# Residual turned on VectorE instead of TensorE, five more feed-forward units as [hi|lo] pairs, four modulation foldings six units later

## The chip, the cores and the metric

One core of one Trainium2 chip runs the whole kernel. The metric is the device time of one execution in microseconds (us); it is given as the median of three runs. Five engines work side by side and meet at semaphores: TensorE (PE, matrix products), VectorE (DVE), ScalarE (ACT), GpSimd (POOL) and SyncE (SP, which issues the loads).

## What is computed

Two transformer blocks in float32 on a sequence of 256 tokens with 1024 channels. The change touches only the feed-forward of each block (`D_FF` is 2816, and both causal convolutions have width 3):

```python
h2 = rmsnorm(x, g)                       # the first block: also * (1 + scale2) + shift2
a, g = split(h2 @ w_up, 2)
a = causal_dwconv3(a, conv_w, conv_b)
x = x + gate2 * ((gelu(a) * g) @ w_down) # the first block
x = x + (silu(a) * g) @ w_down           # the second block; this x is the output
```

`scale2`, `shift2` and `gate2` are slices of the modulation `silu(c) @ w_ada + b_ada`.

## The kernel before

All weights stream through the core in 131 units of 1 MB (128 partitions x 2048). A unit is loaded by SP into one of four `raw` slots; ACT rounds it to `whi` (fp32r, 1.9 us); DVE subtracts to get the rest, `wlo` (`split_low`, 2.3 us); PE multiplies with both. Activations are split the same way, so that each product is whi*hi + whi*lo + wlo*hi. ACT and DVE work three units ahead of PE (`AHEAD`), and a unit may only be rounded and split when PE is through with the unit four earlier (`gemm_done`). PE's wait for `raw_done` says that `wlo` is made.

**A feed-forward** (`ffn(f)`, f = 0 or 1) is 33 units. Its 2816 hidden channels go in 11 steps j = 0 to 10 of 256 channels, each with an `a` unit and a `g` unit of `w_up` and a `d` unit of `w_down`. The order on PE is a0 g0 a1 g1 d0 a2, then g2 d1 a3, g3 d2 a4, ..., and last g10 d9 d10. Every engine's program is written as a loop over these slots c = 0 to 32: in each slot ACT and DVE prepare unit c + 3, and beside it in a `g` slot they do the convolution of step j (`pad_a`, `convolve`), in a `d` slot the gate of step j + 1 (`activate`, `gate_low`, `gate_it`, `round_product`). In the second feed-forward `h` has not been divided by its norm: DVE multiplies `a` by the row factor `spread_r`, and POOL multiplies the activated `fg` by it.

**Two forms of an up unit.** The plain form (`channels`, L1763) is 48 products of 256 columns, whi*hi, whi*lo and wlo*hi for 8 row tiles and 2 channel tiles, into one PSUM bank. The paired form (`paired_channels`, L1798 and L1805) puts hi and lo side by side: 16 products of 512 columns with whi and 16 of 256 with wlo, into two banks. Its upper halves have to be added afterwards: ACT copies them out (`a_low`, `g_low`) and DVE adds (L1503, L1552). Each step's two `a` banks are the next step's too, and so are the two `g` banks. So PE may start `g` of step j + 1 only when DVE has finished the gate product of step j (`glu_done`, L1555), and `a` of step j + 1 only when DVE has `fa` of step j (`a_ready`, L1507). `FIRST_PAIRED = (4, 2)` makes units paired from j = 4 on in the first and j = 2 on in the second feed-forward. The first one's j = 0 and 1 have a wide form of their own.

**The residual.** The second feed-forward sums its output in banks 4 to 7 with tokens on partitions, while the residual `x` has channels on partitions. In slot 2 (a1) PE turns `x` with 16 transposes into banks 4 to 7 (L2245), ACT copies them to `x_rows`, and d0 waits for that (`rows_ready`) before it overwrites these banks. At the end DVE adds the banks to `x_rows` and SP stores it.

**Foldings.** The modulation is made on DVE: 24 pieces of `w_ada` are multiplied by silu(c) and summed (`fold_ada`, L1068, two instructions of 128x1024 for a piece). `build_plan` says behind which unit a piece stands; pieces 10 and above pass through the same `raw` slots. Pieces 20 to 23 make `gate2`, which is first used behind the first feed-forward.

Of the kernel before, what the change touches and what calls it, by code (L numbers as in the profile page):

```python
# [52 lines left out]
def build_plan():  # L53
# [15 lines left out]
    after.update({FFN1 + at: (a,) for a, at in enumerate((9, 12, 15, 18), 20)})  # L69
# [171 lines left out]
def two_blocks(nc, t, out):  # L241
    ctx = ExitStack()
    with ctx:
# [90 lines left out]
        def paired(f, j):  # L334
            return j >= FIRST_PAIRED[f]

# [191 lines left out]
        def _(act):  # L528
# [339 lines left out]
            def ffn(f):  # L868
# [3 lines left out]
                def pad_a(c, j, b, it=0):  # L872

                    if paired(f, j):
                        act.wait_ge(gemm_done, it * BODY + (w0 + c + 1))
                        act.wait_ge(sem(f"a_ready{f}"), it * STEPS + j)
                        copy(a_low[:, :, :], half_of(PAIRED_A[f], 1)).then_inc(sem(A_LOW[f]), 1)
                        return
# [17 lines left out]
                def gate_low(j, it=0):  # L896
                    if paired(f, j):
                        act.wait_ge(gemm_done, it * BODY + (w0 + 3 * j + 1))
                        act.wait_ge(sem(f"glu_done{f}"), it * STEPS + j)
                        copy(g_low[:, :, :], half_of(PAIRED_G[f], 1)).then_inc(sem(f"g_low{f}"), 1)  # L900
# [13 lines left out]
                def slot(c, kind, j, it=0):  # L914
# [124 lines left out]
        def _(dve):  # L1039
# [433 lines left out]
            def ffn(f):  # L1473
# [19 lines left out]
                def convolve(j, b, it=0):  # L1493
# [5 lines left out]
                    if paired(f, j):  # L1499
                        first = FIRST_PAIRED[f]  # L1500
                        inner = fa[:, b, :, 2:S + 2]
                        dve.wait_ge(sem(A_LOW[f]), it * STEPS + (j + 1 - first))
                        ins = V.tensor_tensor(inner, half_of(PAIRED_A[f], 0), a_low[:, :, :], ALU.add)  # L1503
# [31 lines left out]
                def gate_it(c, j, b, it=0):  # L1535
# [13 lines left out]
                    elif paired(f, j):  # L1549
                        n = it * STEPS + (j + 1 - FIRST_PAIRED[f])  # L1550
                        dve.wait_ge(sem(f"g_low{f}"), n)
                        V.tensor_tensor(pair(fp[:, b, :]), half_of(PAIRED_G[f], 0), g_low[:, :, :], ALU.add)\  # L1552
# [860 lines left out]
```

## Time and profile before

| | us |
|---|---|
| Median of 3 runs | 800.76 (800.58 to 800.98) |
| The profiled execution | 800.36 |
| Span of the profile | 798.5 |
| PE busy | 788.4 (99%) |
| DVE busy | 637.5 (80%) |
| ACT busy | 445.1 (56%) |
| First feed-forward, PE | from 199.3 to 385.4 |
| Second feed-forward, PE | from 610.3 to 795.9 |

The times count from the start of the span; what lies outside of it is 800.36 - 798.5 = 1.86 us. The granted clock of PE is at its full level in every slice of the span. A busy share is an average: whether an engine with 80% holds up another is told only by the order of its instructions at one place, with what each waits for, and so most of the rows below are from time lines. In a time line a row has the start, the length, the engine and line, and in brackets how long the engine sat idle before it and for whom. PE's products overlap (a product of 512 columns is listed with 0.39 us and the next one starts 0.23 us later), so PE's pace is read from the starts.

### The profile page before, as it was taken

Reading aid. Unit: us, or ns where it says so; the run is one execution under the profiler, and the core shown is the slowest. Engines: PE = TensorE matmul, PEld = TensorE weight load, DVE = VectorE, ACT = ScalarE, POOL = GpSimd, SP = SyncE. Lnnn points to the kernel's source line nnn. Section 1 sums busy time; section 2 is a strip of 40 time slices with the busy share of each in tenths; the row PEclk is TensorE's granted clock in tenths of the full one; section 3 lists DMA queues with packets and bytes.
Section 4 is the critical chain, followed back from the end, with each engine's and each line's share of the span. In section 5 each row is a group of like instructions: output and inputs, shape, how many; then the busy total and the mean of one; then the engine's idle time right before and its main releaser. Section 6 shows DMA issues by size and latency. Waiting matters only on the chain.

```text
span 798.5 us, 11719 instructions
## 1 busy us (share of the span) xinstructions
PE 788.4 (99%) x4648; PEld 692.1 (87%) x4648; DVE 637.5 (80%) x943; ACT 445.1 (56%) x613; POOL 32.1 (4%) x32
## 2 busy tenths in 40 slices
PE   7899999999999999999999999999999999999998
PEld 7899778889999888888888887888899988888887
DVE  4998999997888997776887898755877777777775
ACT  7848677636556345454876655654436545545451
POOL 2000000000000000000000000000000121111210
PEclk9999999999999999999999999999999999999999
DMA  9997948964636875554354746544544555465411
GB/s 354 418 419 259 355 165 310 391 242 159 215 137 237 318 258 210 207 201 169 125 192 158 263 158 243 180 158 163 206 137 137 207 212 204 158 210 212 167 44 53
DMA packets 25909, 171.96 MB, mean 215 GB/s; under 512 B 2944, under 2 KB 3456, under 8 KB 5888
## 3 DMA queue, kind: packets, MB, share of 16 engines
q1 hardware_dynamic: 25712, 171.21, 58.2%
q8 instruction: 37, 0.61, 0.3%
q14 instruction: 16, 0.13, 0.0%
q10 hardware_dynamic: 144, 0.01, 0.0%
HBM read 170.16 MB, written 1.05 MB: 214 GB/s over the span
## 4 chain that ended last, share of the span: by engine, by line
PE 92%; DVE 5%; ACT 1%; DMA 1%; issue 1%; SPq 0%
PE ps L1763 57%; PE ps L1798 18%; PE ps L1805 9%; PE ps L1859 1%; DVE wlo L1102 1%; PE ps L2039 1%; DMA raw<-in_w_mem_kv 1%; PE ps L2072 1%; PE ps L2010 1%; PE ps L2011 1%; DVE wlo L1097 1%; ACT whi L530 1%; DVE side_x L1068 0%; PE ps L2154 0%; PE ps L2019 0%
## 5 line engine op out<-in xcount | busy, mean ns | idle before, releaser
L1102 DVE TENSOR_TENSOR wlo<-raw,whi 128x2048 fp32r<-128x2048 f32 (+1 forms) x130 | 287.2, 2215 | 62.2 <-ACT whi L530 57.8
L530 ACT ACTIVATE whi<-raw 128x2048 fp32r<-128x2048 f32 (+2 forms) x144 | 251.2, 1756 | 100.2 <-PE ps L1798 42.5
L1763 PE MATMUL ps<-whi,h_two 128*128 128x512 f32 x352 | 110.7, 396 | 0.0
L1763 PE MATMUL ps<-h_two,whi 128*128 128x256 f32 x544 | 99.5, 285 | 1.8 <-DVE wlo L1097 1.6
L1763 PEld LDWEIGHTS ps<-h_two,whi 128*128 128x128 f32 x544 | 84.7, 191 | 2.8 <-DVE wlo L1097 1.8
L1798 PE MATMUL ps<-h_two,whi 128*128 128x512 f32 x336 | 80.4, 390 | 0.0
L1763 PE MATMUL ps<-h_two,wlo 128*128 128x256 f32 x272 | 76.9, 283 | 0.0
L1763 PEld LDWEIGHTS ps<-whi,h_two 128*128 128x128 f32 x352 | 64.8, 188 | 13.3 <-issue 0.7
L1798 PEld LDWEIGHTS ps<-h_two,whi 128*128 128x128 f32 x336 | 62.1, 188 | 12.3
L1763 PE MATMUL ps<-whi,fhi 128*128 128x512 f32 (+1 forms) x178 | 69.0, 388 | 0.0
L1763 PE MATMUL ps<-whi,flo 128*128 128x512 f32 (+1 forms) x178 | 68.9, 387 | 0.0
L1763 PE MATMUL ps<-wlo,fhi 128*128 128x512 f32 (+1 forms) x178 | 68.8, 387 | 0.0
L1763 PE MATMUL ps<-wlo,h_two 128*128 128x512 f32 x176 | 68.7, 390 | 0.0
L1798 PE MATMUL ps<-g_two,whi 128*128 128x512 f32 x288 | 68.5, 390 | 0.0
L1798 PEld LDWEIGHTS ps<-g_two,whi 128*128 128x128 f32 x288 | 53.5, 188 | 10.7
L513 POOL TENSOR_TENSOR fg<-fg,spread_r 128x512 f32<-128x512 f32 x11 | 27.3, 2480 | 740.9 <-ACT fg L530 740.9
L530 ACT ACTIVATE fhi<-fp 128x512 fp32r<-128x512 f32 x22 | 13.9, 632 | 68.7 <-DVE fp L1555 50.1
L1763 PEld LDWEIGHTS ps<-h_two,wlo 128*128 128x128 f32 x272 | 52.1, 191 | 0.0
L1805 PEld LDWEIGHTS ps<-h_two,wlo 128*128 128x128 f32 x336 | 42.3, 191 | 1.8 <-issue 0.7
L1805 PE MATMUL ps<-h_two,wlo 128*128 128x256 f32 x336 | 43.2, 283 | 0.0
L1763 PE MATMUL ps<-whi,yhi 128*128 128x512 f32 (+1 forms) x112 | 40.5, 362 | 0.7 <-DVE wlo L1097 0.7
L1763 PE MATMUL ps<-whi,ylo 128*128 128x512 f32 (+1 forms) x112 | 40.2, 359 | 0.0
(272 smaller groups left out, 1358.8 us busy)
## 6 DMA issues: line engine op xcount, KB each, us to landing
raw<-in_w_up SPq DMA_DIRECT2D x44, 1024.0 KB, 4.8
raw<-in_w_in SPq DMA_DIRECT2D x43, 1024.0 KB, 4.8
raw<-in_w_down SPq DMA_DIRECT2D x22, 1024.0 KB, 4.8
raw<-in_w_ada SPq DMA_DIRECT2D x14, 1024.0 KB, 5.2
raw<-in_branches SPq DMA_DIRECT2D x10, 1024.0 KB, 4.9
raw<-in_w_out SPq DMA_DIRECT2D x4, 1024.0 KB, 7.0
raw<-in_w_o SPq DMA_DIRECT2D x4, 1024.0 KB, 4.8
raw<-in_w_mem_kv SPq DMA_DIRECT2D x3, 1024.0 KB, 11.0
```

Source lines behind the costliest of these rows:

```text
L513: nc.gpsimd.tensor_tensor(fg[:, b, :].rearrange("p (a b) -> p a b", a=2), fg[:, b, :].rearrange("p (a b) -> p a b", a=2), spread_r[:, :].u ...
L530: return nc.scalar.activation(dst, src, func, **kw)
L1097: V.tensor_tensor(wlo[:, w % SPLIT, 0:c], raw[:, slot, 0:c], f32(whi[:, w % SPLIT, 0:c]), ALU.subtract).then_inc(sem("half_lo"), 1)
L1102: V.tensor_tensor(wlo[:, w % SPLIT, c:UNIT], raw[:, slot, c:UNIT], f32(whi[:, w % SPLIT, c:UNIT]), ALU.subtract).then_inc(raw_done, 1)
L1763: ins = mm(out_, l, r, start=start and i == 0, stop=stop and i == 2, **kw)
L1798: ins = mm(ps[:, b, :], wt(whi, w, kt, P * i, P, 256), two[:, :, kt, :], start=start and kt == 0, stop=stop and kt == KT - 1, skip_group_c ...
L1805: ins = mm(ps[:, b, S:2 * S], wt(wlo, w, kt, P * i, P, 256), two[:, 0, kt, :], start=start and kt == 0, stop=stop and kt == KT - 1, skip_g ...
L1859: ins = mm(ps[:, b, S * i:S * i + S], wt(w_, w, kt, P * i, P, 256), a_[:, kt, :], start=kt == 0 and i == 0 and n == 0, stop=kt == KT - 1 a ...
L2010: mm(ps[:, b, 0:first], q[:, 0:P], k[:, 0:first], start=True, stop=True)
L2011: ins = mm(ps[:, b, first:first + 256], q[:, P:2 * P], k[:, 0:256], start=True, stop=True)
L2039: ins = nc.tensor.transpose(ps[:, b, dst:dst + P], probs[:, m, src:src + P], ident[:, :])
L2072: mm(o, v[:, 0, :], pt[:, m, 0:256], start=True, stop=False)
```

## The change

The diff, cut to its core. After the tables its pieces are, in this order: a piece of ACT's slot 2 of the second feed-forward, the new function on DVE, its call in DVE's slot behind `split_low`, PE's up unit, and PE's down unit.

```diff
-    after.update({FFN1 + at: (a,) for a, at in enumerate((9, 12, 15, 18), 20)})
+    after.update({FFN1 + at: (a,) for a, at in enumerate((15, 18, 21, 24), 20)})
...
+ROW_TURNS = 32
-FIRST_PAIRED = (4, 2)
-PAIRED_A, PAIRED_G = ((0, 1), (0, 1)), ((2, 3), (2, 3))
+FIRST_PAIRED = {"a": (3, 1), "g": (3, 0)}
+PAIRED_BANKS = {"a": ((2, 3), (0, 1)), "g": ((0, 1), (2, 3))}
+EARLY_BANKS = {("g", 0): (4, 5), ("a", 1): (6, 7)}
...
-                    if f == 1 and c == 2:
-                        act.wait_ge(sem("turned_in"), 9)
-                        for tt in range(NT):
-                            copy(x_rows[:, tt, :], ps[:, 4 + 2 * tt:6 + 2 * tt, :].rearrange("p a b -> p (a b)"))\
-                                .then_inc(sem("rows_ready"), 1)
...
+                def turn_residual(n):
+                    tt, a, b = n // 16, n // 4 % 4, n % 4
+                    if n == 0:
+                        dve.wait_ge(sem("turned_in"), 8)
+                        dve.wait_ge(sem("x5_ready"), 4)
+                    rows = x_rows[32 * b:32 * b + 32, tt, :].rearrange("p (k c) -> p k c", k=KT)[:, :, 32 * a:32 * a + 32]
+                    V.transpose(rows, x[32 * a:32 * a + 32, :, P * tt + 32 * b:P * tt + 32 * b + 32]).then_inc(sem("rows_ready"), 1)
...
+                    if f and kind == "a":
+                        for n in range(4 * max(j - 2, 0), min(4 * max(j - 1, 0), ROW_TURNS)):
+                            turn_residual(n)
...
+                        if f and j < 2:
+                            pe.wait_ge(sem("x5_ready"), 4)
-                        pe.wait_ge(sem("x5_ready"), 4)
-                        for tt in range(NT):
-                            for k in range(KT):
-                                at = P * (k % 4)
-                                ins = nc.tensor.transpose(ps[:, 4 + 2 * tt + k // 4, at:at + P], x[:, k, P * tt:P * tt + P],
-                                                          ident[:, :])
-                        ins.then_inc(sem("turned_in"), 1)
...
-                    if f and j == 0:
-                        pe.wait_ge(sem("rows_ready"), 2 * NT + 4)
+                        if f and j == 0 and tt == 1:
+                            pe.wait_ge(sem("a_ready1"), 2)
```

So five units change from the plain to the paired form: a3 and g3 of the first feed-forward, g0, a1 and g1 of the second. g0 and a1 of the second take banks 4 to 7, which d0 needs for its sums: d0's second half waits until DVE has taken a1 out of banks 6 and 7. The residual is turned by 32 VectorE transposes, each of 32 partitions x 8 tiles x 32 columns, four of them in each `a` slot from a2 to a9. Pieces 20 to 23 are folded in slots 12, 15, 18 and 21 in place of 6, 9, 12 and 15.

DVE, second feed-forward, from the gate of step 1 to the convolution of step 2 (`fp`: the gate product, `flo`: its rest, `fa`: padded input of the convolution). Before:

```order
L1557 TENSOR_TENSOR fp<-fg,ps 128x512 [waits gate_scaled,gemm_done,act_done1]
L1560 TENSOR_TENSOR flo<-fp,fhi 128x512 [waits fhi_ready1]
L1102 TENSOR_TENSOR wlo<-raw,whi 128x2048 [waits gemm_done,hi_ready] x2
L1498 COPY cw<-vec 128x8 [waits act_done1]
L1503 TENSOR_TENSOR fa<-ps,a_low 128x2x256 [waits a_low1]
L1507 TENSOR_TENSOR fa<-fa,spread_r 128x2x256 [waits a_summed]
```

and with the change:

```order
L1553 TENSOR_TENSOR fp<-ps,g_low 128x512 [waits gate_scaled,g_low1,gemm_done,act_done1]
L1556 TENSOR_TENSOR fp<-fp,fg 128x512 [waits g_summed1]
L1561 TENSOR_TENSOR flo<-fp,fhi 128x512 [waits fhi_ready1]
L1103 TENSOR_TENSOR wlo<-raw,whi 128x2048 [waits gemm_done,hi_ready]
L1571 STREAM_TRANSPOSE x_rows<-x 32x8x32 [waits x5_ready,turned_in]
L1571 STREAM_TRANSPOSE x_rows<-x 32x8x32 x3
L1103 TENSOR_TENSOR wlo<-raw,whi 128x2048 [waits gemm_done,hi_ready]
L1499 COPY cw<-vec 128x8 [waits act_done1]
L1504 TENSOR_TENSOR fa<-ps,a_low 128x2x256 [waits a_low1]
L1508 TENSOR_TENSOR fa<-fa,spread_r 128x2x256 [waits a_summed]
```

Four transposes stand between the two splits, and the gate of step 1 has an addition more; steps 3 to 9 have the four transposes at the same place.

PE, second feed-forward, from the end of g0 to the start of a1. Before:

```order
L1763 MATMUL ps<-g_two,whi 128x256 x2
L1763 MATMUL ps<-g_two,wlo 128x256
L1919 MATMUL ps<-ident,rstd 128x128 [waits ffn2_rstd]
L1919 MATMUL ps<-ident,rstd 128x128
L2245 MATMUL ps<-ident,x 128x128 [waits x5_ready]
L2245 MATMUL ps<-ident,x 128x128 x15
L1763 MATMUL ps<-g_two,whi 128x256 [waits raw_done]
```

and with the change (g0, the two broadcasts, a1, g1):

```order
L1818 MATMUL ps<-g_two,wlo 128x256 [waits x5_ready,raw_done]
L1818 MATMUL ps<-g_two,wlo 128x256 x15
L1811 MATMUL ps<-g_two,whi 128x512 x16
L1932 MATMUL ps<-ident,rstd 128x128 [waits ffn2_rstd]
L1932 MATMUL ps<-ident,rstd 128x128
L1811 MATMUL ps<-g_two,whi 128x512 [waits x5_ready,raw_done]
L1811 MATMUL ps<-g_two,whi 128x512 x15
L1818 MATMUL ps<-g_two,wlo 128x256 x16
L1818 MATMUL ps<-g_two,wlo 128x256 [waits x5_ready,raw_done,spread_r_ready]
```

The 16 transposes are gone from PE, and each up unit is two runs of 16.

DVE, first feed-forward, slots 5 to 7 (the splits for g3 and d2 and the convolution of step 2). Before:

```order
L1102 TENSOR_TENSOR wlo<-raw,whi 128x2048 [waits gemm_done,hi_ready] x2
L1068 ISA raw,small<-raw,cs,vec 128x1024 [waits raw_landed1]
L1068 ISA small 128x1
L1068 ISA raw,small<-raw,cs,vec 128x1024
L1068 ISA small 128x1
L1498 COPY cw<-vec 128x8 [waits act_done0]
```

and with the change:

```order
L1103 TENSOR_TENSOR wlo<-raw,whi 128x2048 [waits gemm_done,hi_ready] x2
L1499 COPY cw<-vec 128x8 [waits act_done0]
L1526 TENSOR_SCALAR fc<-fa,cw 128x256 [waits conv_step0,a_ready0]
L1526 TENSOR_SCALAR fc<-fa,cw 128x256
L1530 SCALAR_TENSOR_TENSOR fc<-fa,cw,fc 128x256 [waits conv_step0] x4
```

The folding of piece 20 is gone from here; it stands in slot 12 now.

## Rows read from the trace of the kernel before

**Rows 1.** The page: busy time and share of the span
```profile
PE 788.4 (99%) x4648; PEld 692.1 (87%) x4648; DVE 637.5 (80%) x943; ACT 445.1 (56%) x613; POOL 32.1 (4%) x32
```

**Rows 2.** PE's time line, first feed-forward, first products of a3, a4, d3, a5
```profile
245.90 0.40 PE L1763 MATMUL ps<-h_two,whi 128*128 128x256 f32 x2
...
262.88 0.39 PE L1798 MATMUL ps<-h_two,whi 128*128 128x512 f32 x1
...
274.00 0.39 PE L1763 MATMUL ps<-whi,fhi 128*128 128x512 f32 x1
...
279.44 0.39 PE L1798 MATMUL ps<-h_two,whi 128*128 128x512 f32 x1
```

**Rows 3.** PE, second feed-forward: g0, broadcasts, transposes, a1, d0, a2, d10
```profile
616.45 0.48 PE L1763 MATMUL ps<-g_two,whi 128*128 128x256 f32 x2
...
622.29 0.38 PE L1919 MATMUL ps<-ident,rstd 128*128 128x128 f32 x2
622.50 0.38 PE L2245 MATMUL ps<-ident,x 128*128 128x128 f32 x2
...
624.17 0.48 PE L1763 MATMUL ps<-g_two,whi 128*128 128x256 f32 x2
...
635.75 0.40 PE L1763 MATMUL ps<-whi,fhi 128*128 128x512 f32 x1
...
641.22 0.39 PE L1798 MATMUL ps<-g_two,whi 128*128 128x512 f32 x1
...
790.20 0.39 PE L1763 MATMUL ps<-whi,fhi 128*128 128x512 f32 x1
```

**Rows 4.** DVE's time line, first feed-forward: the folding of piece 20, gate of step 2
```profile
245.02 1.28 DVE L1068 CUSTOM_DVE_ANT_0 raw<-raw,cs,vec 128x1024 f32<-128x1024 f32 x1
...
247.43 0.17 DVE L1498 COPY cw<-vec 128x8 f32<-128x8 f32 x1
...
252.15 0.68 DVE L1557 TENSOR_TENSOR fp<-fg,ps 128x512 f32<-128x512 f32 x1
```

**Rows 5.** DVE's time line, second feed-forward, steps 0 to 3
```profile
629.80 0.69 DVE L1557 TENSOR_TENSOR fp<-fg,ps 128x512 f32<-128x512 f32 x1 [1.28 <-POOL fg L513]
...
643.61 0.69 DVE L1557 TENSOR_TENSOR fp<-fg,ps 128x512 f32<-128x512 f32 x1 [1.28 <-POOL fg L513]
...
646.80 4.49 DVE L1102 TENSOR_TENSOR wlo<-raw,whi 128x2048 fp32r<-128x2048 f32 x2 [1.11 <-ACT whi L530]
...
658.61 0.69 DVE L1552 TENSOR_TENSOR fp<-ps,g_low 128x512 f32<-128x512 f32 x1 [1.35 <-POOL fg L513]
...
662.53 2.29 DVE L1102 TENSOR_TENSOR wlo<-raw,whi 128x2048 fp32r<-128x2048 f32 x1 [1.11 <-ACT whi L530]
665.53 2.29 DVE L1102 TENSOR_TENSOR wlo<-raw,whi 128x2048 fp32r<-128x2048 f32 x1 [0.71 <-ACT whi L530]
667.74 0.17 DVE L1498 COPY cw<-vec 128x8 f32<-128x8 f32 x1
...
675.13 0.69 DVE L1552 TENSOR_TENSOR fp<-ps,g_low 128x512 f32<-128x512 f32 x1 [1.35 <-POOL fg L513]
```

**Rows 6.** ACT's time line, second feed-forward, slot 2
```profile
631.05 1.92 ACT L530 ACTIVATE x_rows<-ps 128x1024 f32<-128x1024 f32 x2
```

**Rows 7.** DVE's time line, the last two gates and the last rest
```profile
774.46 0.69 DVE L1552 TENSOR_TENSOR fp<-ps,g_low 128x512 f32<-128x512 f32 x1 [1.35 <-POOL fg L513]
...
786.66 0.69 DVE L1552 TENSOR_TENSOR fp<-ps,g_low 128x512 f32<-128x512 f32 x1 [2.23 <-POOL fg L513]
...
788.77 0.69 DVE L1560 TENSOR_TENSOR flo<-fp,fhi 128x512 fp32r<-128x512 f32 x1 [0.70 <-ACT fhi L530]
```

**Rows 8.** DVE's time line at 222 us: three instructions of 256 elements in a row
```profile
222.53 1.27 DVE L1577 SCALAR_TENSOR_TENSOR tmp<-x,small,spread_r 128x256 f32<-128x256 f32 x3
```

**Rows 9.** Groups by form, DVE: count | busy us, mean ns | idle before
```profile
L1319 DVE TENSOR_SCALAR probs<-probs,small 128x256 f32<-128x256 f32 x24 | 7.9, 349 | 0.1
```

**Rows 10.** DVE's time line at 609.83 us: two dependent additions of 256 elements
```profile
609.83 0.88 DVE L1124 TENSOR_TENSOR proj<-proj 128x256 f32<-128x256 f32 x2
```

More of the change, by code:

```diff
@@ L332, in gate_pair, with paired, paired_banks @@
             return p // 2, slice(512 * (p % 2), 512 * (p % 2) + 512)
-        def paired(f, j):
-            return j >= FIRST_PAIRED[f]
+        def paired(f, kind, j):
+            return j >= FIRST_PAIRED[kind][f]
+        def paired_banks(f, kind, j):
+            return EARLY_BANKS.get((kind, j), PAIRED_BANKS[kind][f]) if f else PAIRED_BANKS[kind][f]
         def half_of(banks, low):
@@ L872, in pad_a @@
                 def pad_a(c, j, b, it=0):
-                    if paired(f, j):
+                    if paired(f, "a", j):
                         act.wait_ge(gemm_done, it * BODY + (w0 + c + 1))
                         act.wait_ge(sem(f"a_ready{f}"), it * STEPS + j)
-                        copy(a_low[:, :, :], half_of(PAIRED_A[f], 1)).then_inc(sem(A_LOW[f]), 1)
+                        copy(a_low[:, :, :], half_of(paired_banks(f, "a", j), 1)).then_inc(sem(A_LOW[f]), 1)
                         return
@@ L896, in gate_low @@
                 def gate_low(j, it=0):
[L897 to L900, printed above, removed]
+                    if paired(f, "g", j):
+                        act.wait_ge(gemm_done, it * BODY + (w0 + (3 * j if j else 1) + 1))
+                        if j:
+                            act.wait_ge(sem(f"glu_done{f}"), it * STEPS + j)
+                        copy(g_low[:, :, :], half_of(paired_banks(f, "g", j), 1)).then_inc(sem(f"g_low{f}"), 1)
                 def activate(j, b, it=0):
@@ L1498, in convolve @@
                     V.tensor_copy(cw[:, b, :, :], table[:, :, bass.ds(it * 2 * STEPS + 2 * j, 2)]).then_inc(conv_step, 1)
-                    if paired(f, j):
-                        first = FIRST_PAIRED[f]
+                    if paired(f, "a", j):
+                        first = FIRST_PAIRED["a"][f]
                         inner = fa[:, b, :, 2:S + 2]
                         dve.wait_ge(sem(A_LOW[f]), it * STEPS + (j + 1 - first))
-                        ins = V.tensor_tensor(inner, half_of(PAIRED_A[f], 0), a_low[:, :, :], ALU.add)
+                        ins = V.tensor_tensor(inner, half_of(paired_banks(f, "a", j), 0), a_low[:, :, :], ALU.add)
                         if f:
@@ L1548, in gate_it @@
                         ins.then_inc(sem("glu_done0"), 1)
-                    elif paired(f, j):
-                        n = it * STEPS + (j + 1 - FIRST_PAIRED[f])
+                    elif paired(f, "g", j):
+                        n = it * STEPS + (j + 1 - FIRST_PAIRED["g"][f])
                         dve.wait_ge(sem(f"g_low{f}"), n)
-                        V.tensor_tensor(pair(fp[:, b, :]), half_of(PAIRED_G[f], 0), g_low[:, :, :], ALU.add)\
+                        V.tensor_tensor(pair(fp[:, b, :]), half_of(paired_banks(f, "g", j), 0), g_low[:, :, :], ALU.add)\
                             .then_inc(sem(f"g_summed{f}"), 1)
@@ L2220, in up @@
                         return
-                    if paired(f, j):
-                        pe.wait_ge(sem(f"a_ready{f}" if kind == "a" else f"glu_done{f}"), it * STEPS + j)
-                        paired_channels(w, PAIRED_A[f] if kind == "a" else PAIRED_G[f], (h_two, g_two)[f], kind == "g")
+                    if paired(f, kind, j):
+                        if f and j < 2:
+                            pe.wait_ge(sem("x5_ready"), 4)
+                        else:
+                            pe.wait_ge(sem(f"a_ready{f}" if kind == "a" else f"glu_done{f}"), it * STEPS + j)
+                        paired_channels(w, paired_banks(f, kind, j), (h_two, g_two)[f], kind == "g")
+                        if f and c == 1:
+                            broadcast("ffn2")
+                        if f and c == 2:
+                            pe.wait_ge(sem("spread_r_ready"), 2)
                         return
```

8 lines of the change are left out of this document (2 added, 6 removed).

## Prediction

> **What bounds the kernel now.** I read the busy shares first. PE is busy for 99% of the span, DVE for 80% [rows 1]. I then read PE's time line unit by unit: in both feed-forwards each unit starts when the one before has issued its last product, and a step of three units takes 279.44 - 262.88 = 16.56 us [rows 2]. So every product taken off PE is worth its time, as long as the other engines still deliver. Whether they do is not told by DVE's 80%: DVE works in order, and part of its idle time is delay inside a ring of waits that it can't use. So the third view is DVE's time line in the second feed-forward.
>
> There the ring goes from one gate (the first instruction of `fp`) to the next. From the gate at 658.61 the product is made, ACT rounds it to `fhi`, ACT then rounds the weights of the `a` slot, and DVE splits them at 662.53, for which it sat idle: 3.92 us. The next split follows at 665.53 after an idle 0.71, the convolution part begins at 667.74 (2.21 for a split), and the next gate comes at 675.13, after the convolution, another split, ACT's activation and POOL's product: 7.39 [rows 5]. The ring without the idle 0.71 is 3.92 + 2.21 + 2.21 + 7.39 = 15.73 us. It runs at 16.5 only because PE does. The same trace shows it running free: from the gate at 643.61 to the one at 658.61 the two splits stand back to back (646.80, 4.49 for both) and the round is 15.00. The gate at 643.61 is the plain one, whose way to the split is 646.80 - 643.61 = 3.19, 0.73 shorter, and 15.73 - 0.73 = 15.00 [rows 5]. So per step the second feed-forward has 16.56 - 15.73 = 0.83 us to spare on DVE's ring, not the 3.9 us that DVE is idle.
>
> **PE's part.** First feed-forward: the step with plain a3 and g3 takes 262.88 - 245.90 = 16.98, the paired one 16.56 [rows 2]: 0.42 saved. Second: from g0's first product at 616.45 to d0 at 635.75 are 19.30. In it the 16 transposes take 624.17 - 622.50 = 1.67 and the broadcasts 0.21 [rows 3]. Three paired units at 11.12 / 2 [rows 2] and the broadcasts are 16.89. That is 2.41 saved, so d0 could start at 633.34. If all else hid, the change would be worth 0.42 + 2.41 = 2.83 us.
>
> **First feed-forward, DVE and ACT.** Each paired unit adds a copy on ACT and an addition on DVE. The new wait that comes near is g3's: paired, it waits for the gate of step 2, which ended at 252.15 + 0.68 = 252.83 [rows 4], while g3 would start about 245.90 + 5.54 = 251.44. The folding ahead of it (245.02 to 247.43, 2.41) [rows 4] leaves this place, so the gate ends about 250.4, 1.0 us early. Had it stayed, PE would wait 1.4. The foldings return in slots 12 to 21. The step from 262.88 to 279.44 has one in slot 12 already, at PE's full pace [rows 2], and this feed-forward has no POOL in its ring. The pieces give `gate2` about 50 us before its first use. I cost all this at nothing; behind it PE would be late by what a gate is late.
>
> **Second feed-forward, the start.** ACT loses the two copies that take 1.92 [rows 6], but they were beside PE's work. The gate of step 0 at 629.80 waits for POOL and does not move. It becomes a paired gate, so the split of slot 3 starts 3.92 later, at 633.72 (before, the copies held up ACT's rounding there), and gate 1 stands at 629.80 + 3.92 + 2.21 + 7.39 = 643.32, against 643.61 before [rows 5]. d0 has a new wait: its second half needs a1 out of banks 6 and 7. DVE is through with that two instructions behind the split, about 633.72 + 2.21 + 1.5 = 637.4. PE is there at 633.34 + (641.22 - 635.75) / 2 = 636.1 [rows 3], so PE stands for 1.3 us. Behind it on PE stand a2 and all the rest.
>
> **The transposes.** Four of them stand in every ring from gate 1 to gate 9, that is in eight rounds, between the two splits. Their time T comes out of the 0.83 and then lengthens the step. No row shows a transpose on DVE. Each has 256 elements for a partition. From below: an instruction with one source from SBUF and 256 elements is listed with 0.349 [rows 9]; 0.08 of a listed length overlaps the next one, so 0.27. In the middle, three with two tensor sources took 1.27, a spacing of 0.40 [rows 8]. From above, of two dependent additions of that size the second ended 0.88 after the first began, a spacing of 0.46 [rows 10]. A transpose has one source but moves each element through a rearrangement, so I take the middle of the ends, 0.36, T = 1.44. Nothing excludes a price beyond both ends; the rivals have those. A gain from them is excluded: they only add work to DVE.
>
> The trace has TensorE's side of this trade: 16 full 128x128 blocks in 1.67, 0.10 each [rows 3]. The Trainium skill (VectorE: DVE Perf Modes, The three transpose paths) gives 390 ns for a bf16 128x128 transpose on TensorE and 311 ns on VectorE, and its Rules for kernel authors call VectorE the fastest for 32x32 blocks; by that the move would pay. The row disagrees for TensorE in a stream. At the page's 0.311 for each instruction, an estimate, T would be 1.24 and the sum below +3.5, 803.9 us.
>
> **The sum.** Gate 9 stands at 643.32 + 8 x (15.73 + T) = 769.16 + 8T. The last unit d10 needs the rest `flo` of gate 10. Before, gate 10 came 786.66 - 774.46 = 12.20 after gate 9 (no second split in that round), and `flo` was ready 788.77 + 0.69 - 786.66 = 2.80 later, at 789.46, 0.74 before d10 started at 790.20 [rows 3, 7]. So d10 starts at 769.16 + 8T + 15.00 = 784.16 + 8T, less the 0.42 of the first feed-forward. Against 790.20 this is 8T - 6.46: with T = 1.44, +5.1 us. PE's own saving does not appear, since PE is no longer what is late: it stands before each g unit from about g3 on for 15.73 + 1.44 - 16.56 = 0.6 us, and longest before d10, whose cover of 0.74 is gone. The wait in d0 is swallowed as well. From the profiled execution's 800.36 (the span of 798.5 and 1.86 around it) the sum is 805.4. The median is 0.40 above that execution; I put half of this on top: **805.6 us**. With 0.27 for a transpose it is +2.2, 802.6; with 0.46, +8.3, 808.7.
>
> **Rivals.** (A) Faster: DVE's ring is never late. The place is the wait of each g unit for the last gate in steps 3 to 10. For it speaks that DVE is idle for a fifth of the time [rows 1] and that a gate is done some 3.3 us before its g unit starts (658.61 + 1.41 against about 663.3). Against it: this lead is refilled by only 0.83 a step. It decides at 8T = 4.96, a transpose of 0.155 us. Then the time is 800.36 - 2.83 + 1.3 = 798.8 (797.5 if d0 does not wait either). (B) A float32 transpose takes two passes. Then it costs as much as 512 elements, about 0.61, T = 2.44, and the sum is +13.1, 813.4. For it: nothing shows that the data path turns 4-byte elements at full pace. (C) Between: a transpose of 0.16 to 0.25 gives -1.5 to +1.6 us, about 800.5. (D) The change does what it says on PE, and that part can't fail by itself: the products are counted.
>
> **How the numbers follow.** The forecast, a ring-bound second half with a transpose of 0.27 to 0.46, gets 0.70. (A) gets 0.14, since a ring read off two rounds may hold slack that I don't see. (B), with all above 0.5, gets 0.08, (C) 0.08. A measurement of this kernel tells 0.2%, 1.6 us, from no change. Faster by more: 0.13; within: 0.08; slower: 0.79. The range leaves out (A), and reaches from the upper part of (C) to the lower part of (B): 801.0 to 812.0.
>
> **What would show it.** In the profile after: PE idle before the low run of g units, waiting for DVE's gate product, from about step 3, 0.6 us each; a wait of about 1.3 us in the middle of d0; one of 2 to 3 us before d10; DVE's gates 17.2 us apart from step 2 to 9; no idle time of DVE between the two splits of a step; d0's first product 2.8 us earlier than before; the first feed-forward's step of a3 and g3 at 16.6. The forecast is wrong if the transposes are listed with under 0.2 us each, if gates stay 16.56 apart, or if the rounding of the `a` slot does not follow `fhi` any more.

## The result, and the profile after

The changed kernel takes 811.82 us (median of 4 executions, 810.02 to 811.98) where the kernel before took 800.87 beside it (800.58 to 801.18). The ratio is 1.0132, with a 95% interval from 1.0114 to 1.0149: 10.95 us slower, where 4.8 had been forecast. The profiled execution took 811.76, its span is 810.0, against 798.5 before. Of the executions of the experiments below, two fell far off the others of their kernel, 1584.84 us with no transposes and 863.41 with three, and are left out of the times and ratios given there.

The page of the kernel after, its busy line:

```profile
PE 789.1 (97%) x4552; PEld 687.0 (85%) x4552; DVE 654.8 (81%) x980; ACT 444.4 (55%) x615; POOL 32.1 (4%) x32
```

PE has 96 instructions fewer than in [rows 1] and is busy for a smaller share: it waits now. Its busy time has not become shorter (789.1 against 788.4): a part of it is slower products at the end, of which more below, and a part is the end of the last product ahead of each wait, which no next one overlaps any more. DVE has grown by 17.3 us.

DVE's time line in the second feed-forward, which answers to [rows 5] (columns: start, us, engine, line, operation, output and inputs, count, idle time before and its releaser):

```profile
629.72 0.69 DVE L1553 TENSOR_TENSOR fp<-ps,g_low 128x512 f32<-128x512 f32 x1 [1.35 <-POOL fg L518]
...
643.24 0.69 DVE L1553 TENSOR_TENSOR fp<-ps,g_low 128x512 f32<-128x512 f32 x1 [1.35 <-POOL fg L518]
...
660.83 0.69 DVE L1553 TENSOR_TENSOR fp<-ps,g_low 128x512 f32<-128x512 f32 x1 [1.34 <-POOL fg L518]
...
664.75 2.29 DVE L1103 TENSOR_TENSOR wlo<-raw,whi 128x2048 fp32r<-128x2048 f32 x1 [1.11 <-ACT whi L535]
667.07 1.83 DVE L1571 STREAM_TRANSPOSE x_rows<-x 32x256 f32<-32x256 f32 x4
668.94 2.29 DVE L1103 TENSOR_TENSOR wlo<-raw,whi 128x2048 fp32r<-128x2048 f32 x1
671.15 0.17 DVE L1499 COPY cw<-vec 128x8 f32<-128x8 f32 x1
...
678.54 0.69 DVE L1553 TENSOR_TENSOR fp<-ps,g_low 128x512 f32<-128x512 f32 x1 [1.35 <-POOL fg L518]
...
784.74 0.69 DVE L1553 TENSOR_TENSOR fp<-ps,g_low 128x512 f32<-128x512 f32 x1 [1.35 <-POOL fg L518]
...
796.95 0.69 DVE L1553 TENSOR_TENSOR fp<-ps,g_low 128x512 f32<-128x512 f32 x1 [2.23 <-POOL fg L518]
...
799.06 0.69 DVE L1561 TENSOR_TENSOR flo<-fp,fhi 128x512 fp32r<-128x512 f32 x1 [0.69 <-ACT fhi L535]
```

The ring of waits is the one that the prediction read out of [rows 5]. From the gate at 660.83 to the split at 664.75 are 3.92 us, the two splits are one transposition block apart with no idle time, and from the convolution part at 671.15 to the next gate are 7.39. Its length is 678.54 - 660.83 = 17.71, and over all eight rounds (784.74 - 643.24) / 8 = 17.69; forecast was 17.17. From the start of the first split to that of the second are 668.94 - 664.75 = 4.19 instead of 2.21: **the four transposes cost T = 1.98 us and not 1.44**. In two of the eight rounds they cost 1.86, so the mean is 1.96.

All transposes by their line (ns: smallest, median, largest; first and last start):

```profile
L1571 DVE STREAM_TRANSPOSE x_rows<-x x32: 425/435/441, 649.4 to 774.7; 32x256 f32<-32x256 f32 x32
```

One is listed with 435 ns, and four with 1.83 us from first start to last end, so they start (1.83 - 0.435) / 3 = 0.465 apart: the next one starts 0.03 after the end of the one before, it does not overlap it. The two cheaper rounds are those of transposes 0 to 3 and 16 to 19. Here is the second of them:

```profile
717.91 2.29 DVE L1103 TENSOR_TENSOR wlo<-raw,whi 128x2048 fp32r<-128x2048 f32 x1 [1.11 <-ACT whi L535]
720.12 1.83 DVE L1571 STREAM_TRANSPOSE x_rows<-x 32x256 f32<-32x256 f32 x4
721.98 2.29 DVE L1103 TENSOR_TENSOR wlo<-raw,whi 128x2048 fp32r<-128x2048 f32 x1
```

The first transpose starts 0.08 before the listed end of the split (717.91 + 2.29 = 720.20), where at 667.07 it starts 0.03 behind it. By the code (`a` and `b` of `turn_residual`) transposes 0 and 16 are the only two that read and write from partition 0 on, as the split does. Every other transpose starts its input or its output at another partition than the instruction ahead of it.

PE's time line: the middle of d0, one of the g units, and d10. It answers to [rows 3]:

```profile
633.33 0.39 PE L1776 MATMUL ps<-whi,fhi 128*128 128x512 f32 x1
...
635.82 0.39 PE L1776 MATMUL ps<-wlo,fhi 128*128 128x512 f32 x1
637.39 0.50 PE L1776 MATMUL ps<-whi,fhi 128*128 128x512 f32 x1 [1.18 <-DVE fa L1508]
...
768.58 2.15 PE L1818 MATMUL ps<-g_two,wlo 128*128 128x256 f32 x16 [0.94 <-DVE fp L1556]
...
797.16 0.39 PE L1776 MATMUL ps<-wlo,fhi 128*128 128x512 f32 x1
799.90 0.51 PE L1776 MATMUL ps<-whi,fhi 128*128 128x512 f32 x1 [2.34 <-DVE flo L1561]
800.20 0.63 PE L1776 MATMUL ps<-whi,flo 128*128 128x512 f32 x1
800.63 0.63 PE L1776 MATMUL ps<-wlo,fhi 128*128 128x512 f32 x1
```

The waits stand where they were expected: in the middle of d0, before the low run of the g units, and before d10. PE is late at d10 by 799.90 - 790.20 = 9.70 us against [rows 3]. Behind the last wait, from the second product on, one starts each 0.43 us instead of each 0.23. The windows there show why (columns: the window, its length, busy time of PE, PEld, DVE, ACT, POOL with counts, the granted TensorE clock as a share of full speed, DMA share, GB/s):

```profile
798.00:800.00 2.00, 0.10 (x1) 0.14 (x2) 1.30 (x3) 0.63 (x1) 0.00 (x0) 1.00 0.00 0
800.00:802.00 2.00, 2.00 (x6) 1.57 (x7) 0.35 (x1) 0.00 (x0) 0.00 (x0) 0.55 0.00 0
802.00:804.00 2.00, 2.00 (x7) 1.57 (x6) 0.69 (x1) 0.00 (x0) 0.00 (x0) 0.60 0.00 0
804.00:806.00 2.00, 2.00 (x12) 1.65 (x11) 0.79 (x2) 0.00 (x0) 0.00 (x0) 1.00 0.35 131
```

PE was 2.34 us without work, and in the 3.7 us after it took up work again (799.90 to 803.61) the granted clock was for the most part at the lower of its two levels, 1.2 GHz.

**The whole account**, from the sum's own points to the measured ones, for the profiled execution:

| | forecast | measured | difference |
|---|---|---|---|
| gate 1 (with the 0.42 of the first feed-forward) | 642.90 | 643.24 | +0.34 |
| eight rounds to gate 9 | 137.36 | 141.50 | +4.14 |
| gate 9 to gate 10, and to the end of `flo` | 15.00 | 15.01 | 0.0 |
| PE's pick-up behind `flo` | 0 | 0.15 | +0.15 |
| d10's start to the end of the span | 8.3 | 10.1 | +1.8 |

The 0.34 comes from ahead of the changed code. PE starts the first feed-forward at 199.32 in the trace before and at 199.68 here, and in the traces below, with the same instructions up to there, between 199.40 and 201.11. The 0.36 is inside what executions differ by at this place; what they differ by it for is not shown.

### The profile page after: what moved, and what is told of

It reads as the page before. It is cut to its first block, busy times and chain, and to the rows that moved or that the text cites. A ratio compares the mean times of both kernels' runs of the same rounds, so it can differ in the third digit from the quotient of the medians.

```text
span 810.0 us, 11573 instructions
## 1 busy us (share of the span) xinstructions
PE 789.1 (97%) x4552; PEld 687.0 (85%) x4552; DVE 654.8 (81%) x980; ACT 444.4 (55%) x615; POOL 32.1 (4%) x32
## 4 chain that ended last, share of the span: by engine, by line
PE 69%; issue 20%; DVE 6%; POOL 2%; ACT 1%; DMA 1%; SPq 0%; POOLq 0%; DVEq 0%; ACTq 0%
PE ps L1776 46%; PE ps L1811 10%; PE ps L1818 5%; POOL fg L518 2%; DVE wlo L1103 2%; PE ps L1872 1%; PE ps L2052 1%; DMA raw<-in_w_mem_kv 1%; PE ps L2085 1%; PE ps L2023 1%; PE ps L2024 1%; ACT whi L535 1%; DVE wlo L1098 1%; DVE side_x L1069 0%; PE ps L2167 0%
## 5 line engine op out<-in xcount | busy, mean ns | idle before, releaser
L1776 PE MATMUL ps<-h_two,whi 128*128 128x256 f32 x480 | 87.9, 285 | 1.8 <-DVE wlo L1098 1.6
L1811 PE MATMUL ps<-h_two,whi 128*128 128x512 f32 x368 | 88.0, 390 | 0.0
L1811 PE MATMUL ps<-g_two,whi 128*128 128x512 f32 x336 | 80.0, 390 | 0.0
L1811 PEld LDWEIGHTS ps<-h_two,whi 128*128 128x128 f32 x368 | 68.1, 188 | 13.4
L1776 PEld LDWEIGHTS ps<-h_two,whi 128*128 128x128 f32 x480 | 74.7, 191 | 2.7 <-DVE wlo L1098 1.8
L1811 PEld LDWEIGHTS ps<-g_two,whi 128*128 128x128 f32 x336 | 62.3, 188 | 12.4
L1776 PE MATMUL ps<-h_two,wlo 128*128 128x256 f32 x240 | 67.8, 283 | 0.0
L1818 PE MATMUL ps<-g_two,wlo 128*128 128x256 f32 x336 | 43.8, 285 | 6.5 <-DVE fp L1556 6.5
L1818 PEld LDWEIGHTS ps<-g_two,wlo 128*128 128x128 f32 x336 | 42.1, 191 | 8.5 <-issue 7.7
L535 ACT ACTIVATE fg<-fc 128x512 f32<-128x512 f32 x22 | 13.9, 631 | 64.3 <-DVE fc L1530 64.3
L1818 PEld LDWEIGHTS ps<-h_two,wlo 128*128 128x128 f32 x368 | 46.3, 191 | 1.8 <-issue 0.7
L1818 PE MATMUL ps<-h_two,wlo 128*128 128x256 f32 x368 | 47.2, 283 | 0.0
```

Source lines behind the costliest of these rows:

```text
L535: return nc.scalar.activation(dst, src, func, **kw)
L1776: ins = mm(out_, l, r, start=start and i == 0, stop=stop and i == 2, **kw)
L1811: ins = mm(ps[:, b, :], wt(whi, w, kt, P * i, P, 256), two[:, :, kt, :], start=start and kt == 0, stop=stop and kt == KT - 1, skip_group_c ...
L1818: ins = mm(ps[:, b, S:2 * S], wt(wlo, w, kt, P * i, P, 256), two[:, 0, kt, :], start=start and kt == 0, stop=stop and kt == KT - 1, skip_g ...
```

## Experiments

Unless said otherwise each is the changed kernel with one edit. "Rounds" are the distances of DVE's gates in the second feed-forward.

### How many transposes fit in a round: none, two, three

```diff
-                            turn_residual(n)
+                            if n % 4 < 0:
+                                turn_residual(n)
```

In the other two the bound is 2 and 3. In the place of the residual's turn ACT copies `x` into `x_rows` in slot 4, so that DVE's last additions keep their input. These kernels leave out the turned residual, in whole or in part.

> The changed kernel without its 32 VectorE transposes (x_rows is filled by two ScalarE copies of untransposed x in slot 4, where ScalarE is idle, so the residual part of the output is left out). Ring theory (the transposes lengthen DVE's ring from gate to gate beyond TensorE's step): gates 16.56 us apart, no wait before g units or d10, one wait of about 1.3 us in the middle of d0; 800.9 - 2.8 + 1.3 = 799.4 us. Rival theory (the paired form of five more units, with its added copies and additions, causes a good part of the loss): well above 801, up to 806.

> The changed kernel with two of the four transposes in each a slot (16 of 32, the rest of the residual is left out as in the run without transposes). Ring theory with the spacing of 0.467 us that the changed kernel's trace shows, and 0.1 us before the first: T = 1.03, rounds of 16.76 us, sum 8 x 1.03 - 6.46 = +1.8, so 802.7 us. Rival theory (a fixed loss for each group of transposes, whatever their number): near the changed kernel, 809 to 812.

> The changed kernel with three of the four transposes in each a slot (24 of 32). Ring theory: T = 1.50, rounds of 17.2 us, sum 8 x 1.50 - 6.46 = +5.5, 806.4 us, and if TensorE's clock falls in the wait before d10 some 1.7 us more, 808.1. The step from two to three transposes, 3.7 us, should be twice 8 x 0.467 / 2, that is 8 x 0.467 in full, against a much smaller step from none to two, since 0.83 us a round are free.

Measured: none 799.79 us (ratio 0.9978, 0.9966 to 0.9991), two 804.85 (1.0046, 1.0033 to 1.006), three 809.54 (1.0103, 1.0074 to 1.0132).

With no transpose, DVE's gates and the pair of splits between them:

```profile
661.22 0.69 DVE L1559 TENSOR_TENSOR fp<-ps,g_low 128x512 f32<-128x512 f32 x1 [1.35 <-POOL fg L518]
665.14 4.49 DVE L1109 TENSOR_TENSOR wlo<-raw,whi 128x2048 fp32r<-128x2048 f32 x2 [1.11 <-ACT whi L535]
...
676.95 0.69 DVE L1559 TENSOR_TENSOR fp<-ps,g_low 128x512 f32<-128x512 f32 x1 [1.35 <-POOL fg L518]
```

With two:

```profile
680.08 0.69 DVE L1559 TENSOR_TENSOR fp<-ps,g_low 128x512 f32<-128x512 f32 x1 [1.34 <-POOL fg L518]
...
684.00 2.29 DVE L1109 TENSOR_TENSOR wlo<-raw,whi 128x2048 fp32r<-128x2048 f32 x1 [1.12 <-ACT whi L535]
686.32 0.90 DVE L1578 STREAM_TRANSPOSE x_rows<-x 32x256 f32<-32x256 f32 x2
687.25 2.29 DVE L1109 TENSOR_TENSOR wlo<-raw,whi 128x2048 fp32r<-128x2048 f32 x1
...
696.84 0.69 DVE L1559 TENSOR_TENSOR fp<-ps,g_low 128x512 f32<-128x512 f32 x1 [1.34 <-POOL fg L518]
```

The ring without transposes runs free at 676.95 - 661.22 = 15.73 us, three rounds long, which is the prediction's ring to the hundredth. Two transposes make it 16.76, three 17.25 (679.28 to 696.53), four 17.71: steps of 1.03 for the first two, then 0.49 and 0.46. A transpose therefore costs about 0.47 in the ring, and the first one 0.1 more. By these steps, with the 0.83 to spare, one would fit (0.57, not run) and a second one is already too much (1.03). The round of transpose 16 is 0.12 to 0.15 shorter than its neighbours with two and with three as well (713.62 to 730.27 is 16.65, 713.79 to 730.90 is 17.11): the first one's 0.1 is the overlap that it loses in the other rounds, where it starts at another partition than the split.

The time of two lies 2.15 us above what was expected of it, that of three 1.4 above the 808.1 with a fall of the clock and 3.1 above the 806.4 without; the clock fell in two of its four executions. The cause is the substitute itself: ACT's copies in slot 4 hold up the rounding once (DVE sits idle 3.01 for it instead of 1.11), and the round from gate 1 (643.60) to gate 2 (661.22) is 17.62 long even with no transpose, 1.9 too much. With none DVE wins its lead back before the end, with two or three it doesn't. So the rounds of these runs can be trusted, and the times of two and three only after taking off 1.9.

### What one transpose consists of: its signal, its fixed part, its elements

One signal to the semaphore for four transposes instead of one for each:

```diff
-                    V.transpose(rows, x[...]).then_inc(sem("rows_ready"), 1)
+                    ins = V.transpose(rows, x[...])
+                    return ins
...
+                            if n % 4 == 3:
+                                ins.then_inc(sem("rows_ready"), 4)
```

> The changed kernel with one semaphore signal at every fourth transpose in place of one at each. The transposes are listed with 0.435 us and follow each other 0.467 apart, where other instructions of VectorE follow 0.08 before the listed end. Theory signal (the signals keep them apart): spacing 0.36, T falls by 3 x 0.11 a round, 8 x 0.33 = 2.6 us less, 809.2. Theory transpose (the instruction itself lets nothing overlap): no change, spacing 0.46 to 0.47, 811.8.

DVE's time line, a round's two splits and the transposes between them:

```profile
647.13 2.29 DVE L1103 TENSOR_TENSOR wlo<-raw,whi 128x2048 fp32r<-128x2048 f32 x1 [1.11 <-ACT whi L535]
649.34 1.78 DVE L1571 STREAM_TRANSPOSE x_rows<-x 32x256 f32<-32x256 f32 x4
651.15 2.29 DVE L1103 TENSOR_TENSOR wlo<-raw,whi 128x2048 fp32r<-128x2048 f32 x1
```

Four take 1.78 instead of 1.83, and the eight rounds 17.64 on the mean (643.22 to 784.34) instead of 17.69. The signals are worth 0.05 us in four, not the difference that was looked for. The time was 810.73 (1.0105 to 1.0139), between the two expectations; the clock fell at d10 in two of the four executions, in the changed kernel in three, which moves the median more than the signals can.

Both token tiles in one instruction, 16 transposes of 512 elements instead of 32 of 256, two in a round:

```diff
-                    tt, a, b = n // 16, n // 4 % 4, n % 4
+                    a, b = n // 4 % 4, n % 4
...
-                    rows = x_rows[32 * b:32 * b + 32, tt, :].rearrange("p (k c) -> p k c", k=KT)[:, :, 32 * a:32 * a + 32]
+                    rows = x_rows[32 * b:32 * b + 32, :, :].rearrange("p t (k c) -> p t k c", k=KT)[:, :, :, 32 * a:32 * a + 32]
```

> The changed kernel with 16 transposes of 512 elements a partition (both token tiles at once) in place of 32 of 256, two in each a slot. If an instruction costs a fixed part of about 0.2 us and 1.04 ns an element (0.267 for 256), each takes 0.73, T = 1.57 with the 0.11 ahead: 8 x 1.57 - 6.46 = +6.1, and 1.4 to 1.7 for the clock behind the wait before d10: 808.4 to 808.7. If a transpose costs by the element alone: T unchanged, 811.8.

All of them by their line (ns: smallest, median, largest):

```profile
L1572 DVE STREAM_TRANSPOSE x_rows<-x x16: 692/702/709, 649.4 to 771.4; 32x512 f32<-32x512 f32 x16
```

And two of them in DVE's time line:

```profile
768.32 2.29 DVE L1103 TENSOR_TENSOR wlo<-raw,whi 128x2048 fp32r<-128x2048 f32 x1 [1.11 <-ACT whi L535]
770.64 1.45 DVE L1572 STREAM_TRANSPOSE x_rows<-x 32x512 f32<-32x512 f32 x2
772.12 2.29 DVE L1103 TENSOR_TENSOR wlo<-raw,whi 128x2048 fp32r<-128x2048 f32 x1
```

808.37 us (ratio 1.01, 1.0083 to 1.0116), the eight rounds 17.30 on the mean (643.32 to 781.72). 256 elements more cost 702 - 435 = 267 ns, 1.04 ns an element, and 435 - 267 = 168 ns are fixed. DVE's operations in one pass cost the same for an element: the split of 2048 takes 2.29 us and the addition of 512 takes 0.69, (2.29 - 0.69) / 1536 = 1.04 ns. So a second pass over 4-byte elements, rival (B), is excluded: it would cost twice that for an element. Half as many instructions gave 17.69 - 17.30 = 0.39 a round back, 3.1 us in eight. The median is 3.45 lower, with the clock fallen in two of four executions instead of three.

The Trainium skill (VectorE: DVE Perf Modes, The TRN2 errata) says that an operation from SBUF pays a fixed cost per instruction, and gives (N + 151)/0.96 ns for a float32 addition of two tensors. This row agrees in kind: one element in 1.04 ns, and a fixed part of 168 where the formula has 157. For 256 elements the formula gives 424 ns. As an estimate with that length four times and no overlap, T would have been 1.70 and the prediction's sum +7.1 us.

### The wait before d10 and the clock

Nine products without use stand on PE in the time in which it waits for the last `flo`, into a bank that is free then:

```diff
+WARM = 9
...
+                    if f and last:
+                        pe.wait_ge(sem("a_ready1"), FJ)
+                        for _ in range(WARM):
+                            mm(ps[:, 0, :], whi[:, w % SPLIT, 0:P], whi[:, w % SPLIT, 0:512], ...)
                     pe.wait_ge(sem(f"flo_ready{f}"), j + 1)
```

> The changed kernel with 9 extra products of 512 columns on TensorE into an empty bank, issued in the wait before the last unit d10 (their result is used by nobody). Clock theory: the 1.7 us by which d10's own products take longer than before (7.1 against 5.4) come from the granted clock of 0.55 to 0.60 behind the idle 2.3 us; with the extra products the clock stays at its full level and the time falls by 1.5 to 1.7, to 810.1 to 810.3. Rival theory (d10 is slow because of VectorE's additions out of PSUM beside it, or the extra products only delay d10): 811.8 or above.

PE's time line, the nine products and d10's first three:

```profile
797.27 2.20 PE L2269 MATMUL ps<-whi 128*128 128x512 f32 x9
799.69 0.50 PE L1777 MATMUL ps<-whi,fhi 128*128 128x512 f32 x1 [0.22 <-DVE flo L1562]
800.02 0.39 PE L1777 MATMUL ps<-whi,flo 128*128 128x512 f32 x1
800.25 0.40 PE L1777 MATMUL ps<-wlo,fhi 128*128 128x512 f32 x1
```

810.40 us (809.99 to 810.93; ratio 1.008 to 1.0143). Behind the nine products d10's follow each 0.23 us, and from the start of d10 to the end of the span are 808.2 - 799.69 = 8.5 us instead of 10.1. All four executions had a mean granted clock of 1.000. Of the changed kernel's four, three had 0.998 (811.76, 811.98, 811.87) and one had 1.000, and that one took 810.02. So the fall is worth 1.6 (from the traces) to 1.9 us (from the executions), and it is in the median of 811.82. That the nine products kept the clock up rests on four executions; in the other kernels here that wait 2.3 us at this place it fell in some executions and not in others.

The length of the wait alone doesn't decide whether the clock falls. With three transposes a round PE stood just as long, and in the profiled execution the clock did not fall; nor did it behind waits of 2.35 in those with the large transposes and with a1 plain. PE's time line, d10's first product:

```profile
797.81 0.47 PE L1784 MATMUL ps<-whi,fhi 128*128 128x512 f32 x1 [2.35 <-DVE flo L1567]
```

The window behind it, granted clock 1.00:

```profile
798.00:800.00 2.00, 2.00 (x10) 1.62 (x10) 0.72 (x2) 0.00 (x0) 0.00 (x0) 1.00 0.00 0
```

What differs between executions of one kernel is not shown by these traces.

### The first feed-forward alone

The kernel before, with a3 and g3 of the first feed-forward paired, their banks, and the four foldings moved:

```diff
-    after.update({FFN1 + at: (a,) for a, at in enumerate((9, 12, 15, 18), 20)})
+    after.update({FFN1 + at: (a,) for a, at in enumerate((15, 18, 21, 24), 20)})
...
-FIRST_PAIRED = (4, 2)
-PAIRED_A, PAIRED_G = ((0, 1), (0, 1)), ((2, 3), (2, 3))
+FIRST_PAIRED = (3, 2)
+PAIRED_A, PAIRED_G = ((2, 3), (0, 1)), ((0, 1), (2, 3))
```

> The kernel before with the first feed-forward's part of the change alone: a3 and g3 in the paired form and pieces 20 to 23 folded in slots 12 to 21. By the prediction 0.42 us less and no wait anywhere: 800.4 to 800.5. Rival: a wait of TensorE before g3 or behind the later foldings eats it, 800.9 or more.

> The same without moving the foldings (they stay in slots 6, 9, 12 and 15). By the prediction g3 waits 1.4 us for the gate of step 2, so 800.5 + 1.4 = 801.9, and later steps may wait too. Rival (the foldings do not matter): as the run with them moved, 800.5.

The first took 800.89 us (11 executions) against 800.81 for before, ratio 1.0 (0.9991 to 1.0009). In the trace a3, g3 and d2 take 5.54 + 5.57 + 5.44 = 16.55, and no wait for a gate appears, so the 0.42 are there. They are not seen in the time: the interval reaches 0.7 us to either side, and in the profiled execution PE started the first feed-forward 0.45 later than in the one before (199.77 against 199.32), so that both are through with it at 386.0. The second, with the foldings left where they were, took 802.34 (ratio 1.0016, 1.0007 to 1.0025). Its PE shows the wait of g3 for the gate of step 2:

```profile
254.76 2.14 PE L1805 MATMUL ps<-h_two,wlo 128*128 128x256 f32 x16 [1.37 <-DVE fp L1557]
```

The prediction had 1.4 for it. The moved foldings are worth 802.34 - 800.89 = 1.45 us, and nothing of that is lost where they went.

### The start of the second feed-forward

a1 plain again, into a bank of its own, so that d0 has nothing to wait for:

```diff
-FIRST_PAIRED = {"a": (3, 1), "g": (3, 0)}
+FIRST_PAIRED = {"a": (3, 2), "g": (3, 0)}
...
-                    bank = 2 * (j % 2) + (kind == "g")
+                    bank = j if f else 2 * (j % 2) + (kind == "g")
...
-                        if f and j == 0 and tt == 1:
-                            pe.wait_ge(sem("a_ready1"), 2)
```

> The changed kernel with a1 of the second feed-forward plain in bank 1, so that d0 does not wait; the transposes stay where the change puts them. Ring theory: d0's wait of 1.5 us is not in the sum, since DVE's ring sets the end; only the missing addition of step 1 (0.73 us in the ring) counts: 811.8 - 0.7 = 811.1. Rival (TensorE's waits add up): 811.8 - 1.5 + 0.2 = 810.5 or less.

810.6 us (809.73 to 811.77; ratio 1.011 to 1.0144): no clear answer from the times, since the fall of the clock in two of four executions is larger than the effect. The trace answers. Gate 1 stands 643.06 - 630.26 = 12.80 behind gate 0, in the changed kernel 643.24 - 629.72 = 13.52; the 0.72 that the ring theory gives for one addition and one copy less are there, and from gate 1 on both traces run alike to gate 10 (153.69 and 153.71). The wait of 1.2 in d0 is gone and has taken nothing with it. In this execution gate 0 itself came 0.54 later; 0.42 of that is there already where PE starts the first feed-forward (200.10 against 199.68).

### The same transposes in DVE's idle places

If the ring is what counts and not DVE's busy time, the same 32 transposes must cost nothing where DVE waits anyway. They are spread over the places ahead of splits that wait for ACT, and the place between the gate's product and its rest; two stand ahead of the first slot:

```diff
+                    if f and j < FJ - 1:
+                        turn_next(1)
                     dve.wait_ge(sem(f"fhi_ready{f}"), it * STEPS + (j + 1))
...
+                    if f and (c == 3 or kind == "a" and j >= 2):
+                        turn_next(2)
                     if not before_last and not (f == 0 and c in (0, 3 * FJ - 1)):
                         split_low(w0 + c + AHEAD, it)
-                    if f and kind == "a":
-                        for n in range(4 * max(j - 2, 0), min(4 * max(j - 1, 0), ROW_TURNS)):
-                            turn_residual(n)
```

> The changed kernel with the same 32 transposes at places where VectorE waits for ScalarE: two ahead of the split in each a slot (idle 1.11 us there) and in slot 3, one between the gate product and its rest (idle 0.70), two ahead of the first slot (idle 1.68). Ring theory: they cost the ring nothing or up to 0.1 us a round, less than the 0.83 spare; gates 16.56 apart, only d0's wait of 1.3 to 1.5 left: 799.4 to 799.8. Rival (the 32 transposes cost by their number, wherever they are): near 810.

DVE's time line from a gate to the split behind it:

```profile
675.07 0.69 DVE L1553 TENSOR_TENSOR fp<-ps,g_low 128x512 f32<-128x512 f32 x1 [1.35 <-POOL fg L518]
675.79 0.69 DVE L1556 TENSOR_TENSOR fp<-fp,fg 128x512 f32<-128x512 f32 x1
676.51 0.44 DVE L1573 STREAM_TRANSPOSE x_rows<-x 32x256 f32<-32x256 f32 x1
677.18 0.69 DVE L1563 TENSOR_TENSOR flo<-fp,fhi 128x512 fp32r<-128x512 f32 x1 [0.23 <-ACT fhi L535]
677.91 0.91 DVE L1573 STREAM_TRANSPOSE x_rows<-x 32x256 f32<-32x256 f32 x2
678.99 2.29 DVE L1103 TENSOR_TENSOR wlo<-raw,whi 128x2048 fp32r<-128x2048 f32 x1 [0.17 <-ACT whi L535]
```

799.64 us (11 executions; ratio 0.9986, 0.9977 to 0.9995). Three transposes a round lie in waits of 0.70 and 1.11 that the changed kernel has too. The gates from 643.62 on are 15.72 and 15.73 apart (659.34, 675.07) and then fall back to PE's pace (691.09). The distance from the gate to the split is 678.99 - 675.07 = 3.92, as without them. The kernel does all the work of the changed one, on the same engines, in 12.2 us less, and takes as long as the kernel without any transpose (799.79).

### Both together

The edit is the last one and that of a1:

```diff
-FIRST_PAIRED = {"a": (3, 1), "g": (3, 0)}
+FIRST_PAIRED = {"a": (3, 2), "g": (3, 0)}
...
-                    bank = 2 * (j % 2) + (kind == "g")
+                    bank = j if f else 2 * (j % 2) + (kind == "g")
...
+                    if f and j < FJ - 1:
+                        turn_next(1)
```

> The run with the transposes at idle places, and a1 of the second feed-forward in the plain form in bank 1, so that banks 6 and 7 are free for d0 and its wait is gone. Costs 0.2 us on TensorE, saves d0's wait of 1.3 to 1.5: 798.2 to 798.6, 0.3% under the kernel before. Rival: the wait only moves to d0's start or to g2, since the gates of steps 0 and 1 come late: 799.4.

798.34 us (9 executions, 798.07 to 799.73; ratio 0.9972, 0.9962 to 0.9981), span 796.3. Its gates start at 642.52 and run with the full lead (DVE's time line):

```profile
658.25 0.69 DVE L1553 TENSOR_TENSOR fp<-ps,g_low 128x512 f32<-128x512 f32 x1 [1.35 <-POOL fg L518]
...
673.97 0.69 DVE L1553 TENSOR_TENSOR fp<-ps,g_low 128x512 f32<-128x512 f32 x1 [1.34 <-POOL fg L518]
```

PE has no wait in this feed-forward any more. The gain over before is 2.5 us by the medians (800.81 - 798.34). PE's part alone was worked out as 2.83 in the prediction; 0.2 of that goes back to PE's unit a1, since it is plain (half of the 0.42 of two units), and the rest is within what executions differ by ahead of the first feed-forward. It is the fastest of all kernels here.

## Why the prediction came out as it did, point by point

- **What bounds the kernel.** Right. DVE's ring of waits, 15.73 us, and 0.83 to spare in a step: the ring without transposes measured 15.73 in three rounds. DVE's busy share of 80% would have said otherwise.
- **PE's part.** Right. d0's first product was forecast at 633.34 and stands at 633.33; the 0.42 of the first feed-forward, which that place left out, and a later start of the feed-forwards nearly cancel. The step of a3 and g3 takes 16.55.
- **First feed-forward.** Right in the trace: 0.42 saved, g3 not late, and 1.37 to 1.45 if the foldings had stayed (forecast 1.4).
- **The start of the second.** Right in both places: gate 1 forecast 643.32, measured 643.24; the wait in d0 forecast 1.3, measured 1.2 and swallowed, since removing it moved nothing behind it but what one shorter gate gives.
- **The transposes.** This step failed, in size. The prediction took 0.36, the middle between 0.27 and 0.46, so T = 1.44. Measured is T = 1.96 on the mean of the eight rounds, 0.49 for each, above the upper end. Two things went wrong. The listed length of a transpose, 0.435, is not in the middle of the rows: it lies just above the heaviest of them, whose second addition is listed with 0.88 - 0.46 = 0.42 [rows 10]. And the 0.08 by which the listed lengths of other instructions overlap the next one was taken off the lower bound; between transposes there is a gap of 0.03 instead, and the overlap with the split ahead of them is lost too, 0.1 more. Those 0.08 hold between instructions that neither wait for the one ahead nor start at another partition; the second of the two dependent additions already started 0.03 behind the end of the first. Eight rounds by 0.52 are 4.1 of the 6.4 us by which the sum, 805.4, missed the profiled execution.
- **The end.** The wait of 2 to 3 us before d10 was forecast (2.34 measured) and costed at its own length alone, with d10 at the pace of before. Behind it the clock fell, 1.6 to 1.9 us in three of four executions. No term stood for that: it is the second missing piece. The remaining 0.5 is the later start of the profiled execution and PE's pick-up behind `flo`.
- **The signs.** Gates 17.7 apart, not 17.2; PE idle for 0.94 before the low run of g units, not 0.6 (by the steps it is 17.71 - 16.55 = 1.16), for the same 0.5 of T. The other signs came as named.
- **Rivals.** (A), DVE's idle time is enough: false with the transposes between the splits. It becomes true when they are put in the idle places: 798.8 and 797.5 were its times, 799.64 and 798.34 were measured, 0.8 above each. (B), a second pass: false, though its price lay nearer to the measured time; the right time for the wrong reason. The fixed part of each instruction, the lost overlap and the clock took the place of it.

## What to carry to other kernels

An engine that is busy for 80% may have 5% to spare: read the ring of waits that it stands in, from one event to its next, and compare with the step of the engine that bounds. Work added to such an engine belongs where it waits inside the ring; the same 32 instructions cost 12 us in one place and nothing in another. For an instruction that the trace doesn't have, count its fixed part once for each instruction, take off no overlap if it starts at other partitions than its neighbour, and if the sum leaves the matrix engine idle ahead of its last unit, add the price of a fallen clock as a case of its own.

## What the runs showed that was not expected

- **Transposes that change partitions do not overlap.** 32x256 float32 is listed with 435 ns and starts each 465 ns; 32x512 with 702. Instructions on DVE that wait for nothing start some 0.08 before the listed end of the one ahead, as the copy at 671.15 does behind the split that started at 668.94 with 2.29; one that waits for the result ahead starts 0.03 behind its end (675.07 + 0.69 to 675.79). The transposes wait for no result, and yet start 0.03 behind, but for the two whose input and output start at partition 0 like those of the split ahead. They overlap by 0.08 in this trace and in those with two and three transposes and with one signal. So the gap goes with the change of the starting partition and not with the operation. No run changed only that: an order in which neighbours keep their partitions, as the same block of both token tiles would, was not tried. The signal is some 0.015 us of each.
- **The clock of TensorE** fell to its lower level behind an idle time of 2.3 us at the end of a kernel that had kept it at full speed for 800 us, in three executions of four, and not in the fourth. Filling the wait with nine products kept it up in four of four.
- **GpSimd's product** takes 2.5 to 2.6 us in ten steps and 1.29 in the last, where DVE does no split beside it (ns: smallest, median, largest):

```profile
L518 POOL TENSOR_TENSOR fg<-fg,spread_r x11: 1287/2607/2612, 627.0 to 795.5; 128x512 f32<-128x512 f32 x11
```

It stands in the ring, with 2.61 of the 15.73 us. In the step of the gate at 678.54 it starts at 675.74, the split ends at 674.90 + 2.29 = 677.19, and the product ends 1.16 after that. Since it takes 1.29 alone, it got next to nothing done in the 1.45 us beside the split. The Trainium skill (GPSIMD Engine Reference, Specifications) says that GpSimd shares its SBUF interfaces with VectorE and contends with instructions that have two SBUF inputs, which the split has. The rows agree with that; no run here moved the split away from it, so the cause isn't shown.
